# Prompt's first stage by halves of the tokens, three bursts of weighing, other paces of the norms

### What is the reference?

```python
def _modulation(cond, w, b):
    m = jax.nn.silu(cond) @ w + b
    return jnp.split(m[:, None, :], 6, axis=-1)

def _fourier_mix(h, w_out):            # h: (b, s, 1024), 4 groups of 256 channels
    hg = h.astype(jnp.float32).reshape(b, s, N_FOURIER_GROUPS, FOURIER_GROUP)
    f = jnp.fft.fft2(hg, axes=(1, 3)).real
    return f.reshape(b, s, d).astype(h.dtype) @ w_out

for i in range(DEPTH):
    hp = _rmsnorm(xp, g[0]) * (1.0 + sc_mp) + sh_mp      # the same for xs
    if i % N_MIXERS == 0:
        mp, ms = _fourier_mix(hp, fourier_w_out[j]), _fourier_mix(hs, fourier_w_out[j])
    else:
        ...                            # qkv, dense attention (p), neighbourhood and cached keys (s), out
    xp = xp + gt_mp * _rmsnorm(mp, g[1])
    fp = _rmsnorm(xp, g[2]) * (1.0 + sc_fp) + sh_fp
    xp = xp + gt_fp * _rmsnorm(_swiglu(fp, w_gate[i], w_up[i], w_down[i]), g[3])
```

### Which lines change?

The prompt's tokens are loaded block by block. The first norm, the pass over channels and the pass over tokens take a block at a time. All of the pass over channels now stands before the pass over tokens, the first norm of block 1 after two quarters of block 0. The last eight of the first twelve modulation products stand after the quarters of block 1 in the pass over channels and after those of block 0 in the pass over tokens. The steps of ACT_FOLD and DVE_FOLD are others. Further on, norms advance at other paces: two of three steps for p.0 in the sample's Fourier stage, every second step for p.a, and for s.a every second step within the groups of values. The prompt's attention turns to a second bank from unit 9 on, not 7. In the sample's attention the seven units of a pair of heads are weighed in three bursts (units 0 to 2, 3 and 4, 5 and 6), and the loads of the second pair (keys, values, bias) are issued at step 6 of the 12 that come before the first pair. The ScalarE and VectorE programs follow the same order; the parts left out are the like of those shown. In the pass over tokens ScalarE now empties the even outputs and VectorE the odd ones, where it was by block.

```diff
@@ -341,7 +341,7 @@
         MODS1 = mod_units(1, 0) + mod_units(1, 1)
 
 
-        QUARTERS = (("c", 0), ("c", 1), ("t", 0), ("c", 2), ("t", 1), ("c", 3), ("t", 2), ("t", 3))
+        CHANNELS = [(blk, q) for blk in range(2) for q in range(4)]
 
         def at_groups(gen, where, count):
 
@@ -351,8 +351,8 @@
                 count[0] += 1
             return step
 
-        ACT_FOLD = (12, 15, 18, 22, 26, 30, 36, 40, 44, 50, 52, 54)
-        DVE_FOLD = (20, 24, 28, 33, 37, 41, 44, 47) + tuple(range(48, 56))
+        ACT_FOLD = (20, 23, 26, 29, 32, 34, 40, 43, 46, 50, 52, 54)
+        DVE_FOLD = (27, 30, 33) + tuple(range(43, 56))
 
         def start_steps(ml0, np0):
             count = [0]
@@ -360,15 +360,20 @@
             def step():
                 if count[0] % 2 == 0:
                     next(ml0, None)
-                if count[0] >= 2:
+                if count[0] >= 2 and count[0] % 3 < 2:
                     next(np0, None)
                 count[0] += 1
             return step
 
         def qkv_step(nb, at, vb, share):
 
+
+            count = [0]
+
             def step():
-                next(nb, None)
+                if share == 2 or count[0] % 2:
+                    next(nb, None)
+                count[0] += 1
                 if vb:
                     for _ in range(share):
                         next(at, None)
@@ -533,13 +538,9 @@
                             step()
                     w8.ended(n8, MM, n)
 
-            def first_norm(m00):
-
+            def first_norm(blk):
                 for c in range(8):
-                    if c < 4:
-                        next(m00, None)
-                    for blk in range(2):
-                        pre_stat("p.f", c, blk)
+                    pre_stat("p.f", c, blk)
 
             def shifted(cd):
...
@@ -553,34 +554,32 @@
                                       rhs=bbf[:, cd, q * 2 + cc:q * 2 + cc + 1], start=cc == 0, stop=cc == 1)
                 m.then_inc(*MM.up(n))
 
-            def over_channels(q, step):
-                for tc in range(8):
-                    n = ("cd", q, tc)
+            def over_channels(blk, q, step):
+                for tc in range(4):
+                    n = ("cd", blk, q, tc)
                     b = open_in(psum, n)
-                    blk, o = tc // 4, (tc % 4) * 128
                     for cc in range(2):
-                        if tc % 4 == 0:
+                        if tc == 0:
                             pe.wait_ge(*HP.of((2 * q + cc, blk)))
-                        m = pe.matmul(b.rearrange("p (t n) -> p t n", t=2), lhsT=hT_t["p", blk][:, 2 * q + cc, o:o + 128],
+                        m = pe.matmul(b.rearrange("p (t n) -> p t n", t=2), lhsT=hT_t["p", blk][:, 2 * q + cc, tc * 128:tc * 128 + 128],
                                       rhs=dft256[:, 0:2, cc], start=cc == 0, stop=cc == 1)
                     m.then_inc(*MM.up(n))
                     step()
 
-            def over_tokens(q, step):
-                pe.wait_ge(*EVA.of(("cd", q, 6)))
-                pe.wait_ge(*EVD.of(("cd", q, 7)))
+            def over_tokens(blk, q, step):
+                pe.wait_ge(*EVA.of(("cd", blk, q, 2)))
+                pe.wait_ge(*EVD.of(("cd", blk, q, 3)))
                 for lh in range(2):
-                    for blk in range(2):
-                        n = ("dft", "p", 2 * q + lh, blk)
-                        b = open_in(psum, n)
-                        for half in range(2):
-                            for s2 in range(2):
-                                for t in range(2):
-                                    m = pe.matmul(b[:, half * 256:(half + 1) * 256],
-                                                  lhsT=AB_p[:, q, 4 * blk + 2 * half + s2, t * 256 + lh * 128:t * 256 + lh * 128 + 128],
-                                                  rhs=dft256[:, 2 * t, s2], start=s2 + t == 0, stop=s2 + t == 2)
-                        m.then_inc(*MM.up(n))
-                        step()
+                    n = ("dft", "p", 2 * q + lh, blk)
+                    b = open_in(psum, n)
+                    for half in range(2):
+                        for s2 in range(2):
+                            for t in range(2):
+                                m = pe.matmul(b[:, half * 256:(half + 1) * 256],
+                                              lhsT=AB_p[:, q, 4 * blk + 2 * half + s2, t * 256 + lh * 128:t * 256 + lh * 128 + 128],
+                                              rhs=dft256[:, 2 * t, s2], start=s2 + t == 0, stop=s2 + t == 2)
+                    m.then_inc(*MM.up(n))
+                    step()
 
             def dft_s(step):
@@ -688,10 +687,10 @@
                     i = UNITS_P.index(x)
                     if i == 0:
                         pe.wait_ge(*LNV.of(("s.a", "pre", 0)))
-                    elif i == 7:
+                    elif i == 9:
                         pe.wait_ge(*LNV.of(("s.a", "pre", 1)))
                     else:
-                        pe.wait_ge(*OO.of(UNITS_P[i - 1 if i < 7 else i - 2]))
+                        pe.wait_ge(*OO.of(UNITS_P[i - 1 if i < 9 else i - 2]))
                     pT = pt_p.tile(x)
                     pe.wait_ge(*EVA.of(("v", "p.a", hp // 2, seq * 2)))
                     pe.wait_ge(*EVD.of(("v", "p.a", hp // 2, seq * 2 + 1)))
@@ -820,33 +819,37 @@
                 for hp in range(8):
                     for u in range(7):
                         scores(hp, u)
-                        if u == 0 and hp > 0:
+                        if u == 1 and hp > 0:
+                            weigh(hp - 1, 5)
                             weigh(hp - 1, 6)
-                        if u == 3:
+                        if u == 4:
                             for v in range(3):
                                 weigh(hp, v)
-                        if u > 3:
-                            weigh(hp, u - 1)
+                        if u == 6:
+                            weigh(hp, 3)
+                            weigh(hp, 4)
                         yield
+                weigh(7, 5)
                 weigh(7, 6)
                 for _ in range(3):
                     yield
 
             pe.wait_ge(*CST.of("ones"))
             m00 = mods(mod_units(0, 0))
-            first_norm(m00)
+            for _ in range(4):
+                next(m00, None)
+            first_norm(0)
             pe.wait_ge(*L_F.of("dft256"))
-            for i, (kind, q) in enumerate(QUARTERS):
-                if kind == "c":
-                    over_channels(q, lambda: None)
-                else:
-                    over_tokens(q, lambda: None)
-                if i == 0:
-                    for _ in range(4):
-                        next(m00, None)
-                if i == 1:
-                    shifted(0)
-                if 1 <= i <= 4:
+            for i, (blk, q) in enumerate(CHANNELS):
+                if i == 2:
+                    first_norm(1)
+                over_channels(blk, q, lambda: None)
+                if i >= 4:
+                    next(m00, None)
+            shifted(0)
+            for i, (blk, q) in enumerate(CHANNELS):
+                over_tokens(blk, q, lambda: None)
+                if i < 4:
                     next(m00, None)
             project("p.f", lambda ic, blk: fT_p[blk][:, ic], fourier_p, lambda: None)
             ml0 = mods(mod_units(0, 1))
@@ -866,7 +869,7 @@
             ffn_down("p.0", lambda: next(bg, None))
             for _ in bg:
                 pass
-            bg2 = chain(norm("p.a"), sparse(mods(MODS1[18:]), 8))
+            bg2 = chain(sparse(norm("p.a"), 2), sparse(mods(MODS1[18:]), 4))
             ffn_up("s.0", lambda: next(bg2, None))
             for _ in bg2:
...
@@ -1060,14 +1063,12 @@
                         evac_m(stg_, oc, blk)
                         step()
 
-            def first_norm():
+            def first_norm(blk):
                 for c in range(8):
-                    act.wait_ge(*L_XP[c].of(c))
-                    for blk in range(2):
-                        act.activation(out=hT_t["p", blk][:, c], in_=X("p", c, blk), func=AF.Square).then_inc(
-                            *SQ.up(("p.f", "pre", blk, c)))
-                for blk in range(2):
-                    rstd_of(("p.f", "pre", blk))
+                    act.wait_ge(*L_XP[blk, c // 2].of((blk, c // 2)))
+                    act.activation(out=hT_t["p", blk][:, c], in_=X("p", c, blk), func=AF.Square).then_inc(
+                        *SQ.up(("p.f", "pre", blk, c)))
+                rstd_of(("p.f", "pre", blk))
 
             def prep_s():
                 for q in range(4):
...
@@ -1235,14 +1234,15 @@
             act.wait_ge(*L_C.of("c"))
             act.activation(out=scT, in_=cT, func=AF.Silu).then_inc(*SCT.up("scT"))
             act.wait_ge(*L_S.of("scal"))
-            first_norm()
+            first_norm(0)
             ps = prep_s()
             step = at_groups(ps, ACT_FOLD, [0])
-            for kind, q in QUARTERS:
```

(111 more changed lines are left out.)

### Where does the old version spend its time?

The page is one execution under the profiler, slowest core; times in us unless marked ns, Lnnn a source line. Parts: engine busy times, 40 slices in busy tenths (PEclk is TensorE's granted clock), DMA queues, the critical chain, the costliest instruction groups (busy, mean ns, idle before and its releaser), DMA issues.

```text
span 1337.2 us, 22060 instructions; the slowest of 8 cores (1323.4 to 1337.2 us)
## 1 busy us (share of the span) xinstructions
PE 1225.4 (92%) x7335; PEld 601.4 (45%) x7335; DVE 583.6 (44%) x1029; ACT 581.0 (43%) x1070; POOL 146.2 (11%) x265
## 2 busy tenths in 40 slices
PE   2478999999999999999978999999999999999994
PEld 1143435444444445555544554553344444434442
DVE  0478773731211184211274343754666633327213
ACT  2396566631112275112467655764545314333121
POOL 1100600011100101100000000112111000101100
PEclk9799989999999999999989999999999999999998
DMA  9985873458866736865644653656746244947991
GB/s 201 205 175 147 143 173 66 76 98 139 146 110 115 123 63 116 139 106 89 117 104 107 133 119 65 108 84 102 135 74 115 50 72 88 143 92 115 167 236 66
DMA packets 48973, 157.86 MB, mean 118 GB/s; under 512 B 5953, under 2 KB 12129, under 8 KB 48610
## 3 DMA queue, kind: packets, MB, share of 16 engines
q0 software_dynamic: 34752, 124.17, 55.9%
q1 hardware_dynamic: 14114, 32.28, 7.3%
HBM read 265.91 MB, written 14.68 MB: 210 GB/s over the span
## 4 chain that ended last, share of the span: by engine, by line
PE 77%; DMA 7%; DVE 6%; issue 5%; ACT 4%; SPq 0%; DVEq 0%; POOL 0%; ACTq 0%; POOLq 0%
PE ps L464 35%; PE ps L503 17%; PE ps L528 6%; PE ps L646 5%; DVE tn L1357 3%; DMA w<-adaW 2%; PE ps L663 2%; DMA Xp<-xT_p 2%; DMA wd<-dW 1%; PE ps L599 1%; PE ps L703 1%; PE ps L617 1%; PE ps L752 1%; PE ps L680 1%; PE ps L405 1%
## 5 line engine op out<-in xcount | busy, mean ns | idle before, releaser
L464 PE MATMUL ps<-hT_p,w 128*128 128x512 bf16 x1408 | 319.6, 380 | 1.2 <-DMA w<-guW 1.2
L464 PEld LDWEIGHTS ps<-hT_p,w 128*128 128x128 bf16 x1408 | 131.9, 98 | 162.9 <-issue 14.6
L464 PE MATMUL ps<-hT_s,w 128*128 128x512 bf16 (+1 forms) x880 | 168.1, 347 | 3.2 <-ACT hT_s L962 2.9
L503 PE MATMUL ps<-act_p,wd 128*128 128x512 bf16 x704 | 154.4, 379 | 1.0 <-DMA wd<-dW 1.0
L1037 ACT ACTIVATE sg<-ps 128x512 f32<-128x512 f32 (+1 forms) x110 | 61.4, 558 | 214.2 <-PE ps L464 211.3
L1012 ACT ACTIVATE sq<-ps 128x512 bf16<-128x512 f32 x100 | 57.1, 571 | 200.3 <-PE ps L503 167.5
L1445 DVE TENSOR_TENSOR acc<-acc,sq 128x512 f32<-128x512 f32 x71 | 46.2, 653 | 208.5 <-ACT sq L1012 208.0
L464 PEld LDWEIGHTS ps<-hT_s,w 128*128 128x128 bf16 x880 | 86.2, 99 | 78.5 <-issue 9.7
L503 PEld LDWEIGHTS ps<-act_p,wd 128*128 128x128 bf16 x704 | 68.3, 98 | 83.8 <-issue 2.5
L1229 ACT ACTIVATE pT_s<-ps 128x512 bf16<-128x512 f32 x112 | 63.3, 596 | 55.3 <-DVE ps L1684 34.4
L1419 DVE TENSOR_TENSOR act_s<-sg,ps 128x512 bf16<-128x512 f32 (+1 forms) x66 | 40.1, 608 | 107.4 <-PE ps L464 106.6
(11 more groups left out here) (164 smaller groups left out, 1659.2 us busy)
## 6 DMA issues: line engine op xcount, KB each, us to landing
w<-guW POOLq DMA_DIRECT2D x77, 512.0 KB, 6.7
w<-adaW POOLq DMA_DIRECT2D x48, 512.0 KB, 8.8
wd<-dW POOLq DMA_DIRECT2D x28, 704.0 KB, 8.3
stage<-xtok_s SPq DMA_DIRECT2D x16, 512.0 KB, 19.7
w<-qkW POOLq DMA_DIRECT2D x16, 512.0 KB, 5.7
bm<-BM POOLq DMA_DIRECT2D x16, 384.0 KB, 8.1
wx<-guW POOLq DMA_DIRECT2D x11, 512.0 KB, 14.4
Xp<-xT_p SPq DMA_DIRECT2D x8, 512.0 KB, 23.8
```

The source lines that it names most:

```text
L464: m = pe.matmul(b[:, 0:w], lhsT=wt[:, half, dc], rhs=hT_t[g, blk][:, dc], start=dc == 0, stop=dc == 7)
L503: m = pe.matmul(b[:, 0:w], lhsT=wt[:, fc], rhs=act_t[stg_][:, fc, cols(g, blk)], start=fc == 0, stop=fc == NFC - 1)
```

### How long did it take before?

| what | before |
|---|---|
| median of 3 runs (lowest to highest) | 1339.4 us (1335.07 to 1339.66) |
| the profiled execution, slowest core | 1338.8 us |
| its span, core 1 (cores 1323.4 to 1337.2) | 1337.2 us |
| TensorE busy | 1225.4 us, 92% |
| VectorE, ScalarE busy | 583.6 us, 581.0 us (44%, 43%) |
| TensorE idle in wait for modulation weights | 18.8 us, 4 waits |
| TensorE idle in wait for the first squares (line 1067) | 16.6 us, 6 waits |
| TensorE in the chain that ended last | 77% |
| DMA in that chain | 7% |

### What was predicted before the run?

The prediction took TensorE to bound the kernel nearly everywhere except the first hundred microseconds, where it waits for transfers and bank-emptying engines. Terms of 15 + 4 + 3 = 22 us gave 1317 us, range 1304 to 1331 us (8 in 10).

### Did it help?

Change in run time: -0.53%.

| what | before | after |
|---|---|---|
| median, 11 runs each | 1339.6 us | 1332.7 us |
| ratio of after to before | | 0.9947, 95% interval 0.9927 to 0.9967 |
| the profiled execution, its slowest core's span | 1338.8 us, 1337.2 us | 1331.2 us, 1329.6 us |

The kernel is 0.5% faster, about 7 us, a third of the forecast gain and just outside the range. A few executions of either kernel (up to 1513.6 and 1403.5 us) had one die at a lower clock and are left out of the ratio.

A forecast was written before the change was run, and what follows sets the result against it.

The forecast's parts named there:

- the term that was put smallest: Prompt's attention: slower norms help the 4.5 us wait for exponentials; 3 us counted with the other paces.
- The projection of the prompt starts at 85 us: End of the prompt's first stage: the projection starts near 85 us instead of 104.44 us, 19 us sooner.
- The first half of the reasoning: First stage: the whole pass over channels goes ahead of the wait for late modulation weights, in time idle before.
- only the pass over tokens would be left from 62.38 us on: First stage: behind 62.38 us only the pass over tokens remains, 128 matmuls or 14.6 us, plus 7 us.
- this term: Prompt's pass over tokens: 14.6 us of matmuls, plus 7 us for four more modulation weights and emptying the banks.
- 15 us kept at the start of the sample's Fourier stage: Start of the sample's Fourier stage: of the projection's 19 us, 15 us are kept.
- the 13 folds: VectorE folds 13 of its 16 pieces in the pass over tokens' last five steps and the eight behind it.
- 4 us off for full transfers and late folds together: Before the sample's Fourier stage: full transfers, the late-requested last quarter and VectorE's folds leave 15 of 19 us.
- an unlikely case: First stage: weights, folds and saturated transfers set the pace, TensorE held some 25 us at low clock; 1347 us, slower 7%.
- Nothing lost behind that: Behind the start of the sample's Fourier stage: the 15 us kept there enter the total gain in full.
- 4 us in the sample's attention: Sample's attention: earlier second keys remove 2.9 us of waiting, three bursts save shape changes and small waits; together about 4 us.
- 3 us for the slower norms: Slower norms help the 4.5 us wait for exponentials in the prompt's attention; with the other paces 3 us.

### Why was the prediction wrong?

The forecast was 22 us less, two thirds of it, 15 us, from the first stage; measured were 7 us less, and the first stage gave nothing. The main cause is the order of VectorE's work. The change moved 13 of the 16 folds of the sample's tokens to the last five steps of the prompt's pass over tokens and the eight steps behind. Each fold takes about 2.5 us, VectorE takes its instructions in order, and the copies that the projection of the prompt waits for stand between them. TensorE waited 9.0 us for them on average, against 2.6 us before. With the folds moved five steps back and nothing else changed, the kernel took 1325.1 us, a ratio of 0.990 instead of 0.9947, and that wait was 1.1 us on the slowest core. With the first stage alone changed, all else as before, the ratio was 1.0004; with the folds moved back in that kernel too, 0.9952. The Trainium skill, page "TensorE: Matmul & The Clock Gate", section "Architectural detail: the array is 16× 32×32, not 1× 128×128", calls the queues of ScalarE and VectorE strict FIFO; by that rule a copy can't pass a fold that is written ahead of it, and the trace agrees, with the copy at 100.39 us behind 2.48 us of folding.

The places of these folds account for 6 to 7 us of the 15 us that are missing, as the two pairs of runs show. About 8 us more are missing because the projection itself started later than forecast, and no run took that apart.

That the kernel is faster at all comes from the term that was put smallest. The slower norm ahead of the sample's attention (a step of it after every second group of values instead of every one), with the later switch to a second bank that goes with it, put on the kernel before by itself, gave a ratio of 0.9943, as much as the whole change did. The sign of the forecast was right, but by luck in this respect: the part that should have brought two thirds of the gain brought none.

Point by point:

- **The projection of the prompt starts at 85 us.** It started at 92.5 us, 11.2 us sooner and not 19. The first half of the reasoning held: the pass over channels now fills time in which TensorE waited for modulation weights. What failed is that only the pass over tokens would be left from 62.38 us on. It began at 73.3 us. On the slowest core the modulation product behind the pass over channels ran at 66.08 us, and then came a wait of 5.8 us (5.3 us on average) that the prediction didn't have: VectorE folds twice ahead of the copy for the shift table. That those folds are the cause is read from the timeline; no run moved them. The pass itself was counted at 14.6 us of matmuls and 7 us of waits and took 19.2 us, so this term was not too small.
- **15 us kept at the start of the sample's Fourier stage.** This is the step that failed. 2.3 us were kept. Of the 12.7 us between, 7.8 us are the later start of the projection, and 4.9 us were lost behind it. The prediction named the 13 folds, but counted them as work at the end, against the start of the sample's stage, and not as work in front of copies that TensorE needs at once. It took 4 us off for full transfers and late folds together, and had folds that hold TensorE only as an unlikely case, with 25 us at the lower clock and a slower kernel. They did hold it, with about 8 us at the lower clock (worked out from a mean granted clock of 0.899 over 42 us), and the gains elsewhere covered that. The stage from the projection to the sample's Fourier grew by 8.3 us: on average 6.4 us more of waiting for VectorE, and 1.6 us for the same matmuls at a lower mean clock (0.899 against 0.976).
- **Nothing lost behind that.** The prediction took for granted that a stage that starts 15 us sooner ends 15 us sooner. The sample's two passes (Fourier over tokens, then channels) together took 64.2 us, against 61.3 us before. With the norm that runs in them at its old pace they took 65.3 us, so the slower norm was no loss there. The excess was there with the first stage alone: on average 53.5 against 50.8 us in the first of the two, without more waiting (4.2 us both times) and at a clock of 0.898 against 0.946. With the folds moved back it was 52.5 us at 0.909, so about a third of the excess goes with the folds, and single cores spread by more than that (50.2 to 55.9 us). That the clock's dips follow from the waits ahead of them is an inference from these runs; no run changed the clock by itself.
- **4 us in the sample's attention.** 2.8 us. The wait for the second keys is gone (1.8 us on average; 2.9 us on the slowest core). TensorE is busy 3.0 us less with the same matmuls; the clock, 1.000 against 0.996, is under 1 us of that. Against that, waits for exponentials rose from 2.8 to 4.8 us, and 1.1 us for the division of the pair ahead came in, since more units are weighed at a time. Bursts and loads weren't run apart.
- **3 us for the slower norms.** Too small where it counted and wrong in sign elsewhere. In the prompt's qkv and attention it was 6.4 us. The waits there fell by 2.8 us, about what was counted; what was left out is the clock that comes back with shorter waits (0.971 to 0.995, 3.2 us of busy time). In the up projection of the sample's first FFN the slower norm and the denser modulation products lost 1.6 us, as modulation weights and up weights met in one ring of buffers; with the old paces that stage had 130.0 us again, though the kernel's time couldn't be told from the changed kernel's (ratios of 0.9942 and 0.9947).

The sum by what was measured: 1.3 us lost by the start of the sample's projection, 1.8 us more lost in the two stages of the sample's first FFN, 6.4 and 2.8 us gained in the attentions. That is 6.1 us by stage medians. The ends of the matmuls differ by 4.1 us (small differences lie between the stages listed), those of the slowest core by 7.6 us, and the timed runs by 7 us. The span of one core differs by 7 to 15 us between the executions of the changed kernel that its ratio rests on, and the median of the 8 cores by 4 us, so the stage table doesn't close better than that.

What the folds in front of the copies cost is settled by two pairs of runs. Two things stay open: what the wait for the shift table is worth, and why the time at the lower clock doubles in the sample's Fourier stage when it starts early, where TensorE waits no longer than before.

### What carries over to other kernels?

- Background work that is hung on steps of another stage stands in front of the rest of that stage on the same engine. Place it by asking what the next foreground instruction on that engine is worth: folds of 2.5 us each ahead of copies of 0.7 us cost TensorE 7.8 us in one wait.
- When a stage is compressed, read the new order on each helping engine, not only on the critical one: here the prompt's projection started 11 us sooner, and one tuple of step numbers decided whether 2 or 8 us of it were kept at the start of the next stage (134.8 or 129.5 us, against 137.1 us).
- Background work moved back delays what its end releases. With the folds five steps later the loads of the last quarter were issued 3.3 us later, and a wait of 3.5 us for them came in.
- A change with several parts should be timed by parts. Here the pace of one norm and the bank switch that goes with it gave as much as the whole (0.9943 against 0.9947), and the largest part, the first stage, gave nothing as written (1.0004).

### What did the runs show of the hardware?

A wait can cost twice. TensorE's matmuls run at one of two speeds in these traces. After the wait of 7.76 us in the changed kernel, the eight matmuls of a projection group took 3.44 us, where the group ahead of the wait took 1.89 us. But the slower speed also comes where there was hardly a wait. TensorE's timeline in the sample's Fourier stage, after, on the slowest core (four matmuls of 400 columns each time):

```profile
149.15 0.85 PE L598 MATMUL ps<-dfts,U_lo 128*128 128x400 bf16 x4
149.93 0.34 PE L599 MATMUL ps<-dftx,U_lo 1*128 1x400 bf16 x1
151.47 0.54 PE L410 MATMUL ps<-scT,w 128*128 128x2 bf16 x16 [1.21 <-DMA w<-adaW]
151.88 0.38 PE L437 MATMUL ps<-hT_p,ones 128*128 128x512 bf16 x1
152.09 1.10 PE L598 MATMUL ps<-dfts,U_lo 128*128 128x400 bf16 x4
...
153.97 1.54 PE L598 MATMUL ps<-dfts,U_lo 128*128 128x400 bf16 x4
...
170.39 0.84 PE L598 MATMUL ps<-dfts,U_lo 128*128 128x400 bf16 x4
```

From 0.85 us they go to 1.54 us and stay there for some 17 us, though the wait of 1.21 us is the only one in the stage up to there; then they are back at 0.84 us. These are the levels of 2.4 and 1.2 GHz. The Trainium skill, page "TensorE: Matmul & The Clock Gate", section "Part 1: The HAM clock gate (the "warmup" mystery)", names these two states; the trace agrees, as the granted clock in it is 1.0 or 0.5 and nothing between. I had not expected such a stretch in a stage where TensorE is busy for 49.75 of 53.15 us, nor that a stage with 2.8 us less waiting gives back another 3.2 us of busy time by the clock, as the prompt's attention does. Nor is it the same on every core: in the same execution the stage took between 46.6 and 53.1 us, and three of the eight cores had next to no time at the lower clock in it.
